# Crossing the borders between stages by token tile, in a float32 transformer kernel on one core

### Which function is being tuned?

```python
# first block; the second has the same frame, with no cross-attention,
# and one sparse and one latent mixer ("even", "mla") as its two mixers
for l in range(DEPTH):                        # 2
    x = x + 0.5 * swiglu(rms_norm(x, ffn1_norm[l]), ...)
    x = x + hybrid_mixer(rms_norm(x, mix_norm[l]), ...)          # ends in a product with w_out
    x = x + memory_cross_attention(rms_norm(x, cross_norm[l]), rms_norm(mem, mem_norm[l]), ...)
    x = x + 0.5 * swiglu(rms_norm(x, ffn2_norm[l]), ...)
return rms_norm(x, final_norm)
...
def swiglu(h, w_gate, w_up, w_down):          # 1024 x 2816, 1024 x 2816, 2816 x 1024
    return (jax.nn.silu(h @ w_gate) * (h @ w_up)) @ w_down
```

### Which lines change?

Every border is crossed by token tile. A transpose group is one tile, in two banks of four; the reads of the turned tile are 128 columns wide. The turn of tile 0 is moved into the stage before: ahead of the last piece of an out-projection (`m == 7`), behind the last down product of a feed-forward, and into the setup. A feed-forward begins with the high products of tile 0 for blocks 0 and 1, with the turn of tile 1 between them, then for each of these blocks the high products of tile 1 and the low products of all 256 tokens. Its end takes the last block's hidden values by tile, and the last two down products tile 0 first, with a signal for each half of x. The two mixers of the second block begin with products of tile 0 alone. The final norms, x's load and the store of the output are by tile too. The core of the diff:

```diff
+    def dve_mean(DVE, n, i):
+        for half in range(2):
+            DVE.wait_ge(*squared[n, i, half])
+        DVE.scalar_tensor_tensor(stat[:, 4 + i:5 + i], stat[:, 2 * i:2 * i + 1], EPS, stat[:, 2 * i + 1:2 * i + 2], ALU.add,
+                                 ALU.add).then_inc(*mean_square.tick((n, i)))
+
+    def dve_scale(DVE, n, i):
+        DVE.wait_ge(*rms[n, i])
+        DVE.tensor_scalar(hat[:, i, :], x[:, i, :], stat[:, 4 + i:5 + i], None, ALU.mult).then_inc(*hat_done.tick((n, i)))
+
     def dve_norm(DVE, n, i):
+        dve_mean(DVE, n, i)
+        dve_scale(DVE, n, i)
+
...
+    def pe_turn(PE, n, i):
+        PE.wait_ge(*hat_done[n, i])
+        for q in range(2):
+            emptied = (h_act[n, i] if q == 0 else h_dve[n, i]) if n in PLAIN else h_lo[n, i, 4 * q + 3]
+            b = bank(PE, emptied, 2 * i + q)
+            for k in range(4):
+                t = PE.transpose(psum[:, b, k * P:(k + 1) * P], hat[:, i, (4 * q + k) * P:(4 * q + k + 1) * P], ident[:, :])
+            t.then_inc(*turned.tick((n, i, q)))
...
+    def act_turned(ACT, n, i, qs=(0, 1)):
+        ts = slice(i * P, (i + 1) * P)
+        for q in qs if n not in PLAIN else [q for q in qs if q == 0]:
+            ACT.wait_ge(*turned[n, i, q])
+            for k in range(4 * q, 4 * q + 4):
+                dst = hT if n in PLAIN else (heads_hi if n in CROSS else hT_hi)
+                t = ACT.activation(dst[:, k, ts], turned_tile(n, i, k), ACTF.Copy, scale=gain_of[n](k))
+            t.then_inc(*(h_act.tick((n, i)) if n in PLAIN else h_hi.tick((n, i, q))))
+
+    def dve_turned(DVE, n, i, qs=(0, 1)):
+        ts = slice(i * P, (i + 1) * P)
+        for q in qs if n not in PLAIN else [q for q in qs if q == 1]:
+            DVE.wait_ge(*(turned if n in PLAIN else h_hi)[n, i, q])
+            for k in range(4 * q, 4 * q + 4):
+                if n in PLAIN:
...
+                else:
+                    hi, lo = (heads_hi, heads_lo) if n in CROSS else (hT_hi, hT_lo)
+                    DVE.scalar_tensor_tensor(lo[:, k, ts], turned_tile(n, i, k), gain_of[n](k), hi[:, k, ts].bitcast(F32),
+                                             ALU.mult, ALU.subtract).then_inc(*h_lo.tick((n, i, k)))
+        if n in PLAIN and 1 in qs:
+            t.then_inc(*h_dve.tick((n, i)))
...
+    def pe_gu_hi(PE, f, b, j, i=None):
+        n, s = FFN_NORM[f], b % 2
+        g = GU[s][j]
+        if i != 1:
+            bank(PE, gu_sum[f, b, 1 if b == LAST else None], g)
+            PE.wait_ge(*(gu_hi if b < 2 else gu_lo)[f, b, j])
+        for k in range(KT):
+            if (b, j) == (0, 0):
+                PE.wait_ge(*h_lo[n, i, k])
+            PE.matmul(psum[:, g, :].rearrange("p (c t) -> p c t", c=2)[:, :, tokens(i)], gu_hi_t[:, s, j, k * P:(k + 1) * P],
+                      hT_parts[:, k, :, tokens(i)], start=(k == 0 and i != 1), stop=False, skip_group_check=True)
+
+    def pe_gu_lo(PE, f, b, j):
+        s = b % 2
+        if b < 2:
+            PE.wait_ge(*gu_lo[f, b, j])
+        for k in range(KT):
+            t = PE.matmul(psum[:, GU[s][j], 0:S], gu_lo_t[:, s, j, k * P:(k + 1) * P], hT_hi[:, k, :], start=False,
+                          stop=(k == KT - 1), skip_group_check=True)
+        if j == 1:
+            t.then_inc(*gu_done.tick((f, b)))
...
+    def pe_down(PE, f, b, i):
+        s = b % 2
+        if b == 0:
+            for half in range(2):
+                bank(PE, x_new[FFN_NORM[f] + 1, i, half], ACC[2 * i + half])
+        PE.wait_ge(*dn_lo[f, b])
+        PE.wait_ge(*hid_lo_done[f, b, i if b == LAST else None])
+        for half in range(2):
+            for p, (l, r) in enumerate(((hid_hi_t, dn_hi_t), (hid_hi_t, dn_lo_t), (hid_lo_t, dn_hi_t))):
+                t = PE.matmul(psum[:, ACC[2 * i + half], :], l[:, s, i * P:(i + 1) * P],
+                              r[:, s, half * 512:(half + 1) * 512], start=(b == 0 and p == 0),
+                              stop=(b == LAST and p == 2), skip_group_check=True)
+            if b == LAST:
+                t.then_inc(*dn_done.tick((f, b, i, half)))
+        if b < LAST and i == 1:
+            t.then_inc(*dn_done.tick((f, b)))
+
     def pe_ffn(PE, f):
         n = FFN_NORM[f]
-        turn[0] = GU[0][0]
-        pe_turn(PE, n, lambda k: h_lo[n, k])
-        for b in range(FB):
-            s = b % 2
+        pe_gu_hi(PE, f, 0, 0, 0)
+        pe_gu_hi(PE, f, 0, 1, 0)
+        pe_turn(PE, n, 1)
+        for j in range(2):
+            pe_gu_hi(PE, f, 1, j, 0)
+        for b in range(2):
             for j in range(2):
...
+                pe_gu_hi(PE, f, b, j, 1)
+            for j in range(2):
+                pe_gu_lo(PE, f, b, j)
+        for i in range(NT):
+            pe_down(PE, f, 0, i)
+        for b in range(2, FB):
+            for j in range(2):
+                pe_gu_hi(PE, f, b, j)
+                pe_gu_lo(PE, f, b, j)
+            if b < LAST:
+                for i in range(NT):
+                    pe_down(PE, f, b - 1, i)
+        for i in range(NT):
+            pe_down(PE, f, LAST - 1, i)
+            pe_down(PE, f, LAST, i)
+        following = {END1: END1 + 1, END2: None}.get(n + 1, n + 1)
+        if following:
+            pe_turn(PE, following, 0)
+
+    def act_cross_sum(ACT, f, b):
+        ACT.wait_ge(*gu_done[f, b])
+        ACT.activation(cross_t[:, b % 2, :, :], gu_part(b, None, 1), ACTF.Copy).then_inc(*gu_cross.tick((f, b)))
+
+    def act_gate(ACT, f, b, i=None):
+        ACT.wait_ge(*gu_sum[f, b, i])
...
     def act_ffn(ACT, f):
         n = FFN_NORM[f]
-        act_parts(ACT, n, hT_hi)
...
+        act_turned(ACT, n, 1)
+        for b in range(LAST):
+            act_cross_sum(ACT, f, b)
+            act_next_gu_hi(ACT, f, b + 2, 0)
+            act_gate(ACT, f, b)
+            act_hid_hi(ACT, f, b)
+            act_next_gu_hi(ACT, f, b + 2, 1)
+            act_next_dn_hi(ACT, f, b + 1)
+        act_cross_sum(ACT, f, LAST)
+        for i in range(NT):
+            act_gate(ACT, f, LAST, i)
+        for i in range(NT):
+            act_hid_hi(ACT, f, LAST, i)
+        for j in range(2):
+            act_next_gu_hi(ACT, f, FB + 1, j)
+        act_squares(ACT, n + 1, 0)
+        act_next_dn_hi(ACT, f, FB)
+        if n + 1 == END1:
+            act_squares(ACT, n + 2, 0)
+            act_squares(ACT, n + 1, 1)
+            act_turned(ACT, n + 2, 0)
+            act_squares(ACT, n + 2, 1)
+        elif n + 1 == END2:
+            act_squares(ACT, n + 1, 1)
+        else:
+            act_square(ACT, n + 1, 1, 0)
+            act_turned(ACT, n + 1, 0, (0,))
+            act_square(ACT, n + 1, 1, 1)
+            act_turned(ACT, n + 1, 0, (1,))
...
     def dve_ffn(DVE, f):
         n = FFN_NORM[f]
-        dve_parts(DVE, n, hT_hi, hT_lo)
...
-            DVE.wait_ge(*dn_done[f, FB - 1, i])
-            for half in range(2):
-                xs = x[:, i, half * 512:(half + 1) * 512]
-                DVE.scalar_tensor_tensor(xs, psum[:, ACC[2 * i + half], :], 0.5, xs, ALU.mult,
-                                         ALU.add).then_inc(*x_new.tick((n + 1, i, half)))
-        for i in range(NT):
-            dve_norm(DVE, n + 1, i)
+        dve_turned(DVE, n, 1)
+        for b in range(LAST):
+            dve_sum(DVE, f, b)
+            dve_combine(DVE, f, b)
+            dve_next_gu_lo(DVE, f, b + 2, 0)
+            dve_hid_lo(DVE, f, b)
+            dve_next_gu_lo(DVE, f, b + 2, 1)
+            dve_next_dn_lo(DVE, f, b + 1)
+        for i in range(NT):
+            dve_sum(DVE, f, LAST, i)
+        for i in range(NT):
+            dve_combine(DVE, f, LAST, i)
+        for i in range(NT):
+            dve_hid_lo(DVE, f, LAST, i)
+        dve_next_gu_lo(DVE, f, FB + 1, 0)
+        for half in range(2):
+            dve_ffn_x(DVE, f, 0, half)
+        dve_next_gu_lo(DVE, f, FB + 1, 1)
+        dve_mean(DVE, n + 1, 0)
+        dve_ffn_x(DVE, f, 1, 0)
+        dve_scale(DVE, n + 1, 0)
+        if n + 1 in (END1, END2):
+            dve_end(DVE, "final_norm" if n + 1 == END1 else "final_norm_2", n + 1, 0)
+        dve_ffn_x(DVE, f, 1, 1)
+        dve_next_dn_lo(DVE, f, FB)
+        if n + 1 == END1:
+            dve_norm(DVE, n + 2, 0)
+            dve_norm(DVE, n + 1, 1)
+            dve_end(DVE, "final_norm", END1, 1)
+            dve_turned(DVE, n + 2, 0)
+            dve_norm(DVE, n + 2, 1)
+        elif n + 1 == END2:
+            dve_norm(DVE, n + 1, 1)
+            dve_end(DVE, "final_norm_2", END2, 1)
+        else:
+            dve_turned(DVE, n + 1, 0, (0,))
+            dve_mean(DVE, n + 1, 1)
+            dve_turned(DVE, n + 1, 0, (1,))
+            dve_scale(DVE, n + 1, 1)
...
@@ -562,6 +684,8 @@
             half, ts = ch // 2, slice(i * P, (i + 1) * P)
             if 1 <= m <= len(between):
                 between[m - 1]()
+            if m == 7:
+                pe_turn(PE, n, 0)
             if ch % 2 == 0:
                 out_at[st, i, half] = bank(PE, x_new[n, i, half], 2 * half + i)
             PE.wait_ge(*store_lo[st, ready[ch % 2]])
```

(134 more changed lines are left out.)

115 lines of the change are left out of this document (52 added, 63 removed).

### Where does the old version spend its time?

One profiled execution on the slowest core, in us unless ns is written; L12 is line 12 of the kernel. 1 busy time (PEld: TensorE's weight loads), 2 busy tenths in 40 slices (PEclk: granted clock), 3 DMA queues, 4 the chain that ended last, 5 costly groups with the idle time before them and its releaser, 6 DMA issues.

```text
span 2526.0 us, 30661 instructions
## 1 busy us (share of the span) xinstructions
PE 2382.1 (94%) x12338; PEld 1940.8 (77%) x12338; DVE 1392.1 (55%) x2101; ACT 1167.2 (46%) x1928; POOL 33.7 (1%) x50
## 2 busy tenths in 40 slices
PE   7999998999999999989999899999899999988998
PEld 6888566778878885667788788786688788756886
DVE  5653864366565538643565665434565566434655
ACT  5453433355555435443554554314554454444553
POOL 0001000000000010000000000000000000000000
PEclk9999999999999999999999999979999999989999
DMA  7672322266656624223566466331466566404563
GB/s 225 182 228 92 134 101 100 100 182 186 199 153 198 210 96 153 84 86 132 156 186 198 147 189 196 116 123 67 125 200 194 156 194 184 159 34 125 178 197 109
DMA packets 446117, 383.59 MB, mean 152 GB/s; under 512 B 12557, under 2 KB 376090, under 8 KB 445850
## 3 DMA queue, kind: packets, MB, share of 16 engines
q1 hardware_dynamic: 445706, 380.58, 48.6%
q10 hardware_dynamic: 272, 1.05, 0.1%
HBM read 380.54 MB, written 1.05 MB: 151 GB/s over the span
## 4 chain that ended last, share of the span: by engine, by line
PE 51%; DVE 4%; ACT 2%; issue 0%; POOL 0%; DMA 0%; ACTq 0%; SPq 0%
PE psum L445 16%; PE psum L468 11%; PE psum L450 8%; PE psum L709 3%; PE psum L717 3%; PE psum L571 2%; PE psum L678 1%; PE psum L1284 1%; PE psum L631 1%; PE psum L700 1%; DVE arena_r L407 1%; DVE hat L282 1%; DVE ring_r L556 1%; PE psum L298 0%; PE psum L1415 0%
## 5 line engine op out<-in xcount | busy, mean ns | idle before, releaser
L445 PE MATMUL psum<-arena_r 128*128 128x512 f32 x2816 | 710.2, 394 | 4.4 <-ACT arena_r L402 4.4
L445 PEld LDWEIGHTS psum<-arena_r 128*128 128x128 f32 x2816 | 522.3, 190 | 107.5 <-DVE arena_r L313 6.6
L468 PE MATMUL psum<-arena_r 128*128 128x512 f32 x2112 | 513.0, 392 | 6.5 <-DVE arena_r L517 6.5
L468 PEld LDWEIGHTS psum<-arena_r 128*128 128x128 f32 x2112 | 385.2, 188 | 82.5 <-issue 9.7
L407 DVE TENSOR_TENSOR arena_r<-gu_w,arena_r 128x1024 fp32r<-128x1024 f32 x352 | 429.1, 1221 | 7.6 <-ACT arena_r L402 7.6
L450 PEld LDWEIGHTS psum<-arena_r 128*128 128x128 f32 x2816 | 385.0, 191 | 27.5
L485 ACT ACTIVATE arena<-psum 128x512 f32<-128x512 f32 x176 | 105.1, 597 | 626.9 <-PE psum L450 626.9
L510 DVE TENSOR_TENSOR arena<-psum,arena 128x512 f32<-128x512 f32 x176 | 121.6, 691 | 494.2 <-ACT arena L485 493.9
L450 PE MATMUL psum<-arena_r 128*128 128x256 f32 x2816 | 393.4, 283 | 0.0
L402 ACT ACTIVATE arena_r<-gu_w 128x1024 fp32r<-128x1024 f32 x352 | 368.6, 1050 | 0.0
L418 DVE TENSOR_TENSOR arena_r<-dn_w,arena_r 128x1024 fp32r<-128x1024 f32 x176 | 214.4, 1218 | 3.5 <-ACT arena_r L413 3.5
(11 more groups left out here) (278 smaller groups left out, 2114.7 us busy)
## 6 DMA issues: line engine op xcount, KB each, us to landing
gu_w<-in_ffn_w_gate SPq DMA_DIRECT2D x176, 512.0 KB, 4.0
gu_w<-in_ffn_w_up SPq DMA_DIRECT2D x176, 512.0 KB, 5.4
dn_w<-in_ffn_w_down SPq DMA_DIRECT2D x176, 512.0 KB, 5.9
ring<-in_w_in SPq DMA_DIRECT2D x14, 2048.0 KB, 8.3
ring<-in_ev_w_in SPq DMA_DIRECT2D x5, 2048.0 KB, 7.9
ring<-in_cross_wk SPq DMA_DIRECT2D x4, 2048.0 KB, 9.5
ring<-in_cross_wv SPq DMA_DIRECT2D x4, 2048.0 KB, 7.9
ring<-in_w_out SPq DMA_DIRECT2D x4, 2048.0 KB, 9.0
```

The source lines that it names most:

```text
L445: PE.matmul(psum[:, g, :], gu_hi_t[:, s, j, k * P:(k + 1) * P], flat(hT_parts[:, k, :, :]), start=(k == 0), stop=False, skip_group_check=True)
L468: t = PE.matmul(psum[:, ACC[2 * i + half], :], l[:, s, i * P:(i + 1) * P], r[:, s, half * 512:(half + 1) * 512], start=(b == 0 and p == 0) ...
```

### How fast was the old version?

| what | value |
|---|---|
| median of 3 runs | 2526.05 us (2522.79 to 2529.78) |
| profiled execution | 2527.29 us; span 2526.0 us |
| granted TensorE clock, mean | 0.97 |
| PE busy | 2382.1 us (94%) |
| DVE busy, ACT busy, POOL busy | 1392.1, 1167.2, 33.7 us |
| PE, gate and up, 512 columns (L445) | 710.2 us for 2816 |
| PE, gate and up, 256 columns (L450) | 393.4 us for 2816 |
| PE, down, 512 columns (L468) | 513.0 us for 2112 |
| PE waiting at its first transposes of a border (L295) for `hat` | 23.1 us in 9 waits, longest 8.6 |
| PE waiting at the second ones (L298) | 12.4 us in 9 waits |
| PE waiting in the down product (L468) for low hidden values | 6.5 us in 8 waits |

### What did the forecast say?

The tensor engine, 94% busy, was taken as the bound, so only idle time and added border work count. Terms 14 + 5 + 2 - 0.5, about 20 us, shaded to 15, gave 2541 us, range 2519 to 2554.

### Faster or slower?

The kernel now needs 0.96% more time.

The changed kernel takes 2549.45 us (median of 5 runs, 2548.74 to 2551.26) against 2526.05 us for the kernel before (also five runs, 2522.74 to 2529.78); the ratio is 1.0096, 95% interval 1.0083 to 1.0109: 23.4 us slower.

The account below looks back on a forecast made before the run.

Parts of the forecast that it names:

- the turn wait 3.0 us ahead of the last piece: Out-projection into a feed-forward, four times: tile 0's turn, now ahead of the last piece, idles the tensor engine some 3.0 us.
- the two gate-up blocks end 2 us later: Same four borders: the two blocks end 22.1 us after tile 0's x is complete, 20.1 before; about 2 us lost.
- the first down product wait 1.5 us more: Same four borders: block 0's 5.2 us hidden chain outlasts some 3.8 us of products, newly exposing about 1.5 us.
- the end of a feed-forward: Eight ends: half a product, not a full one, covers the last down product's tile chain; about 0.7 us more, 5 us.
- the two hybrid mixers: Before each, transposes of memory hid the norm; now a turn waits for tile 0, about 1 us, twice.
- This shading: The sum of about 20 us was lowered to 15 for waits that may have been counted twice.
- a smaller second store: The second store is smaller: 0.5 us gained, subtracted in the sum.
- the other borders gain and lose about alike: Borders other than those charged separately: gains and losses about even, so nothing was added for them.
- The rival: Tile 0's products fill waits of 2 to 8 us at feed-forward and mixer borders, shorter chains: near 2512 us; faster 0.19.

### Why was the prediction right, and where its sum was off?

The forecast was slower, 2541 us with a range of 2519 to 2554; measured were 2549.45 us. The direction and the mechanism held; the size was too small by 8 us.

The main cause, as the runs show it: at the four borders from an out-projection into a feed-forward, the turn of tile 0 (its 8 transposes on the tensor engine) was put ahead of the out-projection's last piece, while VectorE came to tile 0's x some 2.7 us late, behind 5.9 us of weight splitting. TensorE stood still for 3.2 to 3.7 us with that piece ready to run. With nothing but the splitting of block 1's weights moved to the end of the out-projection, the waits fell from 3.2 to 3.7 us to 0.9 to 1.4 us and the kernel took 2532.96 us, so 16.5 of the 23.4 us came back. The same move, with an early table load beside it, in the kernel before measured 2522.61 us against 2523.64 us, no difference: the late tile 0 is harmless without the new place of the turn.

Point by point:

- The forecast had the turn wait 3.0 us ahead of the last piece. The trace has 3.17 to 3.67 us. Right.
- It had the two gate-up blocks end 2 us later by it and the first down product wait 1.5 us more, 14 us for four borders. Measured were 15.4 us (115.5 to 130.9). The size is nearly right, but the parts are not quite these. The wait of the first down product is 1.55 us, as said, and in five feed-forwards, the first of the kernel among them. The two blocks ended 2.9 us later ahead of feed-forward 7 (23.0 us behind the update that completes tile 0, against 20.2). What the forecast left out is the clock: at three of the four borders it fell to 0.67 to 0.70 over the turn and the last piece behind the wait, and the two took 5.3 us instead of the 3.68 at the border where it stayed 1.00. The second of the two levels, 1.2 GHz, was granted in part of that stretch. Against the kernel before, which had a low clock at these borders in other work, I estimate this at 2.7 of the 15.4 us, from the growth of 3.2 us at the border without it. The Trainium skill, "TensorE: Matmul & The Clock Gate", Part 1, says that an engine that has idled is given half the clock until it has been busy again. The trace agrees with it at three borders; at the fourth, behind 3.17 us of idle time, no low clock shows.
- That the first down product is newly exposed is shown: a tiny Silu that loads ScalarE's function table (1.28 us) in idle time brought 2544.35 us, 5.1 us back. The load is in the chain of 5.2 us by which block 0's hidden values are made, and the products behind block 0's gate and up must cover that chain. Before, these were two high and two low products in full, 5.6 us (2336.83 to 2342.41); now they are two high halves and two low products, 3.8 us. So in the kernel before the load was covered. The Trainium skill, "ScalarE: Activation LUTs", section "What ACT_TABLE_LOAD costs", gives 1283 ns for the load, as this trace has it, and 1380 ns of drain besides; here Silu starts 1.31 us after the activation before it ended, so no run here shows the drain.
- It charged the end of a feed-forward with 0.7 us, eight times, 5 us. The last down product waited 1.19 us at all eight ends, but only five of them had waited 0.58 us before; three had waited 1.22 already. So these waits grew by 3.0 us (6.5 to 9.5), and even that is not a loss by itself. With the old order of the last two down products the kernel took 2549.06 us, the same: these waits vanished, and those of the transposes for `hat` rose by 8.4 us. The term counted a wait as a cost without what it buys, tile 0 a half product earlier, and took one end for all.
- It gave 1 us to each of the two hybrid mixers, for a turn of tile 0 that now waits. That turn waited 0.77 us both times, but the stretches with these two mixers, outside the borders above, grew by 1.1 us in one and shrank by 1.7 us in the other. No run isolates this term.
- It added these up to about 20 us and shaded them to 15 for waits counted twice. This shading is the step that failed in size, by 5 of the 8 us that the forecast was short. The unshaded 20.5 us lie 3 us below the measured 23.4, and the agreement is partly luck: the ends were charged with too much, the clock with nothing, and the 1.4 us by which the kernel's first down product came later were not in the sum. The 0.5 us expected from a smaller second store were 1.8 us behind the last down product.
- It let the other borders gain and lose about alike. With the splitting moved and the early Silu the kernel took 2528.25 us, 4.6 above the kernel before beside it (ratio 1.0016, 1.0007 to 1.0026). So tile-wise crossing gains nothing in all even where it isn't held. Against the old kernel with the same two moves the four borders into a feed-forward are 5.8 us shorter (112.4 against 118.3). But the stretches between first and last down products, with the direct borders between two feed-forwards, are 6.8 us longer, and the start and the mixers 5.5 us.
- The rival, that tile 0's products would fill the present waits and bring 2512 us, didn't come about: the waits of the transposes for `hat` fell from 35.5 to 32.4 us only, and TensorE's idle time moved ahead of work that had been ready.

What stays open: what causes the last 4 us or so. The traces place them inside the feed-forwards and in the mixers, each of which is longer by 5 to 7 us while the borders into a feed-forward are shorter, but no run takes one of these parts back. That the clock is a cost of its own is read from the windows; no run took the clock away and left the wait.

### What carries over to other kernels?

Before moving work ahead of something that is ready to run, ask when its input is ready on every engine that the input passes, and what else that engine's fixed order holds in front of it: the wait that ends last may hide another engine's lateness, and a new order lays it open. Count a wait at its new place by what stands behind it, because the clock may be low behind it: here a hole of 3.2 to 3.7 us ahead of dense products made them 1.6 us longer at three borders of four. When two products are regrouped by halves, look for the chain that they were covering, and don't count a wait as a loss until you know what starts earlier by it.

### What did the runs show of the hardware that was not expected?

- The low clock cost what the work under it made of it. Behind a wait of 3.17 or 3.67 us the granted clock over the next 5.2 to 5.6 us was 0.67 to 0.70 at three borders, and 1.00 over 4.2 us at the fourth (wait 3.17 us); behind waits of 0.9 to 1.4 us it stayed 1.00. So of two waits of 3.17 us in one execution, one was followed by work that took 1.6 us longer. In the kernel before, the low clock fell on a half-idle stretch instead (0.74 over 5.7 us, 3.05 of them busy).
- Of 16.5 us that came back when the waits for `hat` were shortened, only 9.0 were in those waits; TensorE's busy time fell by 6.9 us for the same products.
- Splitting 512-column products into pairs of 256 columns was almost free: 256 more matmuls added 5.1 us of busy time, and the low products of the same loop took 3.1 us less.
